# A two-layer transformer tail on one core: the position encoding of the key/value compression moves from its operand into a column of its product

### What is the reference?

```python
proj = h @ w_in
q, kc, vc, ks, vs, kwn, vwn, gl = jnp.split(proj, splits, axis=-1)
n_c = (S - CMP_BLOCK) // CMP_STRIDE + 1          # 31 blocks of 32 tokens, stride 16
tok_idx = starts[:, None] + jnp.arange(CMP_BLOCK)[None, :]

def compress(t, pe, w1, w2):
    blk = t[:, tok_idx] + pe[:, None, :]
    blk = jnp.moveaxis(blk, 3, 2).reshape(B, n_c, N_KV, CMP_BLOCK * HEAD_DIM)
    return jax.nn.gelu(blk @ w1) @ w2

k_cmp = compress(kvh(kc), pe_k, w1_k, w2_k)
v_cmp = compress(kvh(vc), pe_v, w1_v, w2_v)
```

### What was edited?

The 16 additions on VectorE go. ScalarE lays out `cin` in their place by 16 plain copies without the encoding. The encoding itself becomes one more column of `cin`, put there by one copy on VectorE, so that the product has 125 columns in place of 124; the last column of the product is the encoding's part, the same for every block, which ScalarE copies to `hid_bias` and gives to the gelu as its bias. On TensorE the two mean products are put behind the third unit in place of the sixth, and the compression's product also waits until the first bank is drained. The wait of the gelu for ten drained units goes.

```diff
         def hidden(kv, tile):
-            at = NKV * NCMP * tile
-            return ps[:, 4 * kv, at:at + NKV * NCMP]
+            at = (NKV * NCMP + 1) * tile
+            return ps[:, 4 * kv, at:at + NKV * NCMP + 1]
...
-                if p == 5:
+                if p == 2:
                     pe.wait_ge(square_added, ADDS["a_ffn"])
                     for x in range(2):
                         pe.matmul(bank(4 + x), ones_d, sums_a[:, x, :], start=True, stop=True).then_inc(mean_done, 1)
...
             pe.wait_ge(w1_in, 16)
+            pe.wait_ge(tile_drained, AO + IN_UNITS + 4)
             for kv in range(2):
-                pe.wait_ge(cin_ready, kv + 1)
+                pe.wait_ge(cin_ready, kv + 2)
...
+            for kv in range(2):
+                act.wait_ge(tile_drained, AO + IN_UNITS + 2 * kv + 2)
+                for g in range(NKV):
+                    rows, at = slice(64 * (g % 2), 64 * (g % 2) + 64), NCMP * (2 * (g % 2) + g // 2)
+                    for ab in range(2):
+                        ins = act.copy(cin[64 * ab:64 * ab + 64, kv, :, at:at + NCMP].rearrange("p c b -> p b c"),
+                                       proj[rows, 8 + 2 * kv + g // 2, 16 * ab:16 * ab + 16 * NCMP].rearrange("p (b c) -> p b c", c=16))
+                ins.then_inc(cin_ready, 1)
             act.wait_ge(gl_biased, 1)
             act.activation(gateA, gateA, ACT.Sigmoid).then_inc(gate_ready, 1)
-            act.wait_ge(tile_drained, AO + IN_UNITS + 10)
             for kv in range(2):
+                act.wait_ge(hc_ready, 2 * kv + 2)
                 for tile in range(2):
-                    act.wait_ge(hc_ready, 2 * kv + 2)
-                    act.activation(hg[:, kv, tile].rearrange("p a b -> p (a b)"), hidden(kv, tile),
-                                   ACT.Gelu_apprx_tanh).then_inc(hg_ready, 1)
+                    act.copy(hid_bias[:, kv, tile, :], hidden(kv, tile)[:, NKV * NCMP:]).then_inc(bias_kept, 1)
+                for tile in range(2):
+                    act.wait_ge(bias_kept, 2 * kv + tile + 1)
+                    act.activation(hg[:, kv, tile].rearrange("p a b -> p (a b)"), hidden(kv, tile)[:, 0:NKV * NCMP],
+                                   ACT.Gelu_apprx_tanh, bias=hid_bias[:, kv, tile, :]).then_inc(hg_ready, 1)
...
-            for p in range(4):
-                drain_in(p)
             dve.wait_ge(pe_in, 16)
-            dve.wait_ge(tile_drained, AO + IN_UNITS + 4)
-            for kv in range(2):
-                for g in range(NKV):
-                    rows, at = slice(64 * (g % 2), 64 * (g % 2) + 64), NCMP * (2 * (g % 2) + g // 2)
-                    for ab in range(2):
-                        ins = dve.tensor_tensor(
-                            cin[64 * ab:64 * ab + 64, kv, :, at:at + NCMP].rearrange("p c b -> p b c"),
-                            proj[rows, 8 + 2 * kv + g // 2, 16 * ab:16 * ab + 16 * NCMP].rearrange("p (b c) -> p b c", c=16),
-                            pe2[rows, kv, 16 * ab:16 * ab + 16].unsqueeze(1).broadcast_to([64, NCMP, 16]), ALU.add)
-                ins.then_inc(cin_ready, 1)
-            for p in range(4, IN_UNITS):
+            dve.tensor_copy(cin[:, :, :, NKV * NCMP:], pe2.unsqueeze(3)).then_inc(cin_ready, 1)
+            for p in range(IN_UNITS):
                 drain_in(p)
```

More of the change, by code:

```diff
@@ L281, in program @@
         wg = small[:, 0:3 * NH * DK].rearrange("p (a b) -> p a b", a=DK)
-        pe2 = small[:, 384:448].rearrange("p (a b) -> p a b", a=2)
+        pe2 = small[:, 384:416].rearrange("p (a b) -> p a b", a=2)
         w2 = small[:, 448:704].rearrange("p (a b c) -> p a b c", a=2, b=2)
@@ L290, in program @@
         w1 = wide.take(2, CMP_POS // 2, 256)
-        cin = wide.take(2, CMP_POS // 2, NKV * NCMP)
+        cin = wide.take(2, CMP_POS // 2, NKV * NCMP + 1)
+        hid_bias = wide.take(2, 2, 1)
         a2 = Region(after)
@@ L1517, in program @@
         vt_turned_b, vt_copied_b, gate_flipped = sem("vt_turned_b"), sem("vt_copied_b"), sem("gate_flipped")
+        bias_kept = sem("bias_kept")
         def turn_values(pe, src, first, groups, turned, copied, banks=(6, 7)):
@@ L2432, in layout @@
         "a_gate": np.ascontiguousarray(a_in[:, D + 1536:].reshape(DK, P, 3 * NH).transpose(1, 0, 2)),
-        "pe": np.ascontiguousarray(np.stack([np.tile(g["a_pe_k_2"][0].T, (2, 1)), np.tile(g["a_pe_v_2"][0].T, (2, 1))], 1)),
+        "pe": np.ascontiguousarray(np.stack([g["a_pe_k_2"][0], g["a_pe_v_2"][0]]).reshape(2, 2, CMP_POS // 2, DH)
+                                   .transpose(1, 3, 0, 2).reshape(P, 2, CMP_POS // 2)),
         "w1": np.ascontiguousarray(np.stack([g["a_w1_k_2"][0], g["a_w1_v_2"][0]]).reshape(2, 2, CMP_POS // 2, DH, 256)
```

### What did one profiled run look like?

How to read it: one execution, slowest core, us unless ns; L and a number is a source line. 1 busy time by engine, 2 the same in 40 slices (tenths; PEclk the granted TensorE clock), 3 DMA queues, 4 the chain that set the end, 5 groups by cost and what they waited for, 6 DMA issues and landing times.

```text
span 3098.1 us, 34637 instructions
## 1 busy us (share of the span) xinstructions
PE 2804.3 (91%) x11696; PEld 1771.8 (57%) x11696; DVE 1947.5 (63%) x5035; ACT 872.3 (28%) x1664; POOL 1184.5 (38%) x838
## 2 busy tenths in 40 slices
PE   9898999977778877799998989999999989999998
PEld 3345444422223322344457668887888767788876
DVE  8956777787888887777668875443022177544411
ACT  4731111111111111111112873222132167522222
POOL 5303333444434442443320334444444334344442
PEclk9999999999999999999999999999999999999999
DMA  4128999999999998999984112222222222122222
GB/s 129 49 95 358 421 418 413 403 422 420 421 422 421 421 422 354 404 420 420 416 357 146 44 53 94 96 95 95 95 86 91 72 82 79 48 95 95 97 93 74
DMA packets 128350, 715.31 MB, mean 231 GB/s; under 512 B 15750, under 2 KB 19990, under 8 KB 62375
## 3 DMA queue, kind: packets, MB, share of 16 engines
q0 software_dynamic: 74352, 543.06, 42.4%
q1 hardware_dynamic: 52792, 168.10, 16.1%
q10 hardware_dynamic: 1072, 2.47, 0.2%
HBM read 711.24 MB, written 2.34 MB: 230 GB/s over the span
## 4 chain that ended last, share of the span: by engine, by line
PE 60%; DMA 21%; DVE 10%; ACT 4%; issue 3%; POOL 2%; another core or an unknown queue 0%; SPq 0%; DVEq 0%; ACTq 0%; POOLq 0%
PE ps L528 32%; DMA arena<-in_peer_uv,arena 15%; PE ps L762 12%; DMA ring<-in_peer_uv,arena 4%; PE ps L1864 3%; PE ps L1320 2%; DVE arena L1046 2%; PE ps L793 2%; PE ps L1336 2%; PE ps L1307 2%; PE ps L1925 2%; POOL arena L1108 1%; ACT arena L1358 1%; DMA n<-in_peer_uv,arena 1%; PE ps L709 1%
## 5 line engine op out<-in xcount | busy, mean ns | idle before, releaser
L762 PE MATMUL ps<-arena 128*128 128x512 f32 x1792 | 842.3, 615 | 148.3 <-DVE arena L1057 147.2
L1108 POOL DMA_INDIRECT arena<-in_peer_uv,arena x448 | 469.6, 1048 | 802.6 <-PE ps L762 655.4
L1046 DVE CUSTOM_DVE_ANT_0 arena<-arena,sq 128x1024 f32<-128x1024 f32 x448 | 531.2, 1223 | 246.8 <-DMA arena<-in_peer_uv,arena 244.4
L762 PEld LDWEIGHTS ps<-arena 128*128 128x128 f32 x1792 | 337.2, 195 | 605.7 <-issue 348.1
L406 POOL TENSOR_TENSOR w_lo<-ring,w_hi 128x1024 fp32r<-128x1024 f32 (+1 forms) x156 | 416.2, 2668 | 527.4 <-ACT w_hi L419 527.4
L528 PE MATMUL ps<-n_hi,w_lo 128*128 128x512 f32 x992 | 388.7, 392 | 0.0
L528 PE MATMUL ps<-n_hi,w_hi 128*128 128x512 f32 x992 | 387.9, 391 | 0.7 <-issue 0.4
L528 PE MATMUL ps<-n_lo,w_hi 128*128 128x512 f32 x992 | 385.4, 393 | 0.2 <-DVE n_lo L455 0.2
L910 ACT ACTIVATE arena<-arena,tok_scale 128x2 f32<-128x2 f32 x256 | 75.7, 296 | 1055.6 <-DVE arena L1046 1053.8
L419 ACT CAST w_hi<-ring 128x1024 fp32r<-128x1024 f32 (+1 forms) x156 | 173.8, 1114 | 667.5 <-PE ps L528 667.5
L528 PEld LDWEIGHTS ps<-n_hi,w_hi 128*128 128x128 f32 x992 | 186.2, 188 | 44.6 <-issue 2.6
(11 more groups left out here) (304 smaller groups left out, 4150.1 us busy)
## 6 DMA issues: line engine op xcount, KB each, us to landing
ring<-in_a_up SPq DMA_DIRECT2D x44, 512.0 KB, 3.2
ring<-in_b_up SPq DMA_DIRECT2D x44, 512.0 KB, 3.2
ring<-in_a_in SPq DMA_DIRECT2D x40, 512.0 KB, 7.7
ring<-in_w_q SPq DMA_DIRECT2D x32, 512.0 KB, 8.2
ring<-in_b_q SPq DMA_DIRECT2D x24, 512.0 KB, 3.2
ring<-in_a_down SPq DMA_DIRECT2D x16, 704.0 KB, 3.9
ring<-in_b_down SPq DMA_DIRECT2D x16, 704.0 KB, 3.9
ring<-in_w_in SPq DMA_DIRECT2D x16, 512.0 KB, 3.2
```

The lines of the kernel that those rows point to most:

```text
L762: mm = pe.matmul(bank(2 * (tt % 2) + q), diag[:, no % DIAGS, r, :], uvrow[p][r][:, D + 512 * q:D + 512 * q + 512], start=slot + r == 0, st ...
L1046: ins = dve.tensor_tensor_reduce(out=u, in0=u, in1=ntok[:, tt, :], scale=1.0, scalar=0.0, op0=ALU.mult, op1=ALU.add, accum_out=dots[:, p, ...
L1108: pool.indirect_dma_start(uvrow[p][r], None, t["peer_uv"], bass.IndirectOffsetOnAxis(ap=expert_id[:, tt, slot + r:slot + r + 1], axis=0)). ...
```

### What were the times without the change?

| | us |
|---|---|
| median of three runs | 3101.03 (3096.98 to 3105.33) |
| the profiled execution's own time | 3100.35 |
| its span in the trace | 3098.1 |
| TensorE (PE) busy in the span | 2804.3 (91%) |
| VectorE (DVE) busy | 1947.5 (63%) |
| ScalarE (ACT) busy | 872.3 (28%) |
| GpSimd (POOL) busy | 1184.5 (38%) |

### What happened to the run time?

The kernel needs nearly the same time, 0.24% less.

The changed kernel took 3091.35 us (median of 20 runs, 3086.65 to 3097.89) beside 3099.78 us for the kernel before in 20 runs: a ratio of 0.9976, 95% interval 0.9969 to 0.9982, or 7.4 us less (5.6 to 9.6). The change made the kernel faster by 0.24%.

What follows compares the result with a forecast made beforehand. The prediction took VectorE to bound the stretch ahead of layer A's attention. Second turns 7.6 us sooner and 0.9 us from the clock gave 8.5 us (0.27%), hence 3092.5 us, between 3088 and 3097.5.

Steps and rivals of the forecast that it cites:

- VectorE set the end of the stretch, and TensorE sets it afterwards: Ahead of layer A's attention, TensorE waits 6.1 us on VectorE; with 17.2 us off VectorE, TensorE becomes the limit.
- The residual was to be done within about 10 us of the projection's last unit: On VectorE, last drains and residual follow within about 10 us of the last unit, inside the compression product's 14.45 us.
- The gain was put down to the 17.2 us of additions that leave VectorE: Taking the encoding's 17.2 us off VectorE lets its other work keep up with TensorE's units.
- The projection's units and the product were to end 1.9 us sooner: On TensorE, mean products (1.88 us) fall into a 2.3 us weight wait; the product may end at about 1675.2.
- One turn and its copy between the product and the second group of turns, 1.2 us: After the compression's product, an estimated 1.2 us brings the second turns to 1676.4 in place of 1684.05: 7.6 us.
- 0.9 us from the clock: In the turns and small products behind them, granted clock near 1.0 in place of 0.72: an estimated 0.9 us.
- ScalarE's copies take 0.6 to 1.06 us each, out of the way: ScalarE's 16 copies of 496 elements take 10 to 17 us from about 1639, done before TensorE needs them.
- The wider product and the bias copies, some tenths: The compression's wider product and the copies of the bias were to cost some tenths of a microsecond.
- What is saved there reaches the end: What follows the stretch is serial, so the whole 8.5 us, 0.27%, should reach the kernel's end.
- its 8.5 us: Whole forecast gain ahead of layer A's attention: 7.6 us from earlier second turns and 0.9 us from the clock.

### Why was the prediction right about the time, and where its steps missed?

The main cause of the 7.4 us is that VectorE's tail no longer outlasts the compression's product. Before, VectorE came to scale the residual and form the gate's bias only as the product ended, and TensorE stood idle for 6.06 us, then ran its last small products at a granted clock of 0.58. After, all of that lies inside the product's 14.46 us. From the product's start to the attention's first product the trace shows 26.34 us before and 18.88 us after, a gain of 7.46 us beside the measured 7.4 us (5.6 to 9.6).

- **VectorE set the end of the stretch, and TensorE sets it afterwards: right.** The wait changed sides: VectorE now waits 6.56 us for TensorE, which is busy for 18.50 of the 18.88 us behind the product's start. The residual was to be done within about 10 us of the projection's last unit, and was 7.6 us behind it.
- **The gain was put down to the 17.2 us of additions that leave VectorE: sufficient, but not needed.** With the mean products moved three units up and nothing else, all 17.2 us of additions still on VectorE, the kernel took 0.9972 of the time before (0.9960 to 0.9983), and the part behind the product's start was 18.88 us too. With ScalarE's layout, the column and the bias alone it was 0.9969 (0.9957 to 0.9981), and 18.88 us again. VectorE kept TensorE idle for 6.06 us; starting it 9.5 us sooner hides that (its first drain began 28.27 us into the stretch before, and 18.73 us with the mean products moved alone), as does taking 17.2 us off it (there it began later, at 30.15 us). The two halves stand in for each other, and what either has to spare beyond the lag is worth nothing. The prediction didn't see this: it gave the earlier mean products only the 1.9 us of TensorE's time that they fill, and not the earlier start of VectorE.
- **The projection's units and the product were to end 1.9 us sooner, as the mean products fill a wait for weights: missed, 0.5 us.** From the stretch's start to the product it was 44.71 us before and 44.21 us after. The mean products did fill most of a wait for weights (2.30 us before, 0.92 us after), but the last unit's weights now kept TensorE waiting 1.35 us, where it was 0.48 us before. In three more executions, one with each half of the change and one with some small loads issued later, this part took 45.90, 47.03 and 44.71 us. In the first two the fifth unit's weights kept TensorE waiting 2.38 and 4.21 us; in the third they didn't, and it ran this part at a lower granted clock (0.92, where the other two had 0.96). The spread of 2.3 us is wider than the 1.9 us.
- **One turn and its copy between the product and the second group of turns, 1.2 us: right.** The second group began 1.22 us after the product's end (1673.27 to 1674.49).
- **0.9 us from the clock: half its size.** The stretch from the second group of turns to the attention went from 4.95 to 3.20 us, 1.75 us. The prediction worked from a mean granted clock of 0.72 over 12 us; the idle part has no work to slow, and the part with the work ran at 0.58: at 0.50, the lower of the two levels (1.2 GHz), for its first 3.45 us. Of that work, 16 small products took 1.80 us in place of 1.08. The Trainium skill's page "TensorE: Matmul & The Clock Gate", section "What's actually happening", lists 1.2 GHz as the state of an idle engine and 2.4 GHz as that of a busy one; the trace agrees, with 0.50 right behind an idle time of 6.06 us, and 1.00 over the same work in the changed kernel, where TensorE had been idle for 0.35 us.
- **ScalarE's copies take 0.6 to 1.06 us each, out of the way: the place right, the size too small.** They took 1.15 us each from start to start (18.40 us for 16), more than VectorE's additions of the same shape, whose writes step by 124 values where these step by 125 (17.20 us), and ended 3.9 us before TensorE started the product.
- **The wider product and the bias copies, some tenths: not seen.** The product took 14.46 us beside 14.45 us, and the part behind its start was 18.88 us with them and, where only the mean products were moved, without them.
- **What is saved there reaches the end: right.** 7.46 us behind the product's start, 7.4 us in the time. Of the forecast's terms the units were 1.4 us too much and the clock 0.85 us too little, which brings its 8.5 us to the 7.96 us that the trace shows for the whole stretch. That the two misses partly cancel is luck.

### What carries over to other kernels?

Find by how much the late engine is late, not how much work it can lose: here the lag was 6 us, and a single constant (when two products are issued) hid it as fully as moving 17.2 us of work to another engine. Where a change joins two cures of one lag, run each alone before crediting either. And price what follows an idle gap at the clock granted behind the gap, not at the mean over both.

### What did the runs show of the hardware?

A copy of 64 x 496 float32 values on ScalarE, whose writes step by a row of 125 values, took 1.14 us by the trace's mean, where a dense copy of 128 x 384 out of `ps` took 0.48 us. The Trainium skill's page "ScalarE: Activation LUTs", section "What ACT_TABLE_LOAD costs", has 186 ns and 0.833 ns an element for an activation with immediate operands. Carried over to a copy, that gives an estimate of 0.51 us for 384 elements, near the trace; and of 0.60 us for 496, about half of what the trace has, so here the measurement decides. Whether the stride, the short inner runs or the other source cause it wasn't tried.

The fifth unit's weights kept TensorE waiting 0.92 to 4.21 us in the four executions whose timelines show such a wait behind the first units, where the compression's 4 MB of weights land in the same time; that spread, of the size of the effects studied, isn't explained here.
